# Rounding two regions of SBUF up to 32 bytes instead of 512

## The edit

The start of the weight ring and that of the arena are rounded up to the next multiple of 32 bytes instead of 512, and the padding tensors shrink accordingly. `whi` then begins at 32,896, 128 bytes past a multiple of 512, and the arena at 75,328, 64 past. The small tensors between them (`vec`, `con` and others) move down by 384 bytes and those behind the arena by 448. `wraw` stays where it was. No instruction is added, removed or reordered.

```diff
         wraw = fixed("wraw", [P, RAW, BLK])
-        fence = nc.sbuf_base
-        ring_at = (fence + 511) // 512 * 512
-        fixed("split_ring", [P, (ring_at - fence) // 4 + 2 * SPL * BLK])
+        ring_at = (nc.sbuf_base + 31) // 32 * 32
+        fixed("split_ring", [P, 2 * SPL * BLK])
         whi, wlo = (nc.alloc_sbuf_tensor_at(n, [P, SPL, BLK], F32R, offset=ring_at + 4 * j * SPL * BLK)
                     for j, n in enumerate(("whi", "wlo")))
...
         NT = 74
         fence = nc.sbuf_base
-        fixed("arena", [P, (fence + 511) // 512 * 128 - fence // 4 + NT * T])
-        off0 = (fence + 511) // 512 * 512
+        fixed("arena", [P, NT, T])
+        off0 = (fence + 31) // 32 * 32
```

## What the kernel has to compute

```python
def reference(x, c, ..., norm_f_2):
    x = first_block(x, c, ...)                    # RWKV-7 + MLP, attention + MLP
    return second_block(x, c_2, ctx_2, ...)       # mLSTM, Fourier mixer

def sq_relu_mlp(h, w_up, w_down):
    return jnp.square(jax.nn.relu(h @ w_up)) @ w_down

def wkv7_scan(r, decay, k, v, a_vec, b_vec):      # in each head, over the tokens
    S = S * w_t + (S @ a_t) b_t^T + v_t k_t^T
    y_t = S @ r_t

def fourier_branch(hmod, w_in, w_out):
    u, z = jnp.split(hmod @ w_in, 2, axis=-1)
    f = jnp.fft.fft2(u.reshape(groups), axes=(1, 3), norm='ortho').real
    return (f * jax.nn.silu(z)) @ w_out
```

## The kernel as it stood

| | before |
|---|---|
| time, median of 3 | 3289.23 us (3288.45 to 3290.86) |
| the profiled execution's own time | 3290.86 us |
| its span in the profile | 3289.0 us |
| TensorE matmul busy | 2911.5 us, 89% |
| VectorE busy | 1512.3 us, 46% |
| ScalarE busy | 775.4 us, 24% |
| GpSimd busy | 1416.5 us, 43% |
| moved by DMA | 345.11 MB, mean 105 GB/s |

### Its profile

One profiled execution on the slowest core, in us unless ns is written; L12 is line 12 of the kernel. 1 busy time (PEld: TensorE's weight loads), 2 busy tenths in 40 slices (PEclk: granted clock), 3 DMA queues, 4 the chain that ended last, 5 costly groups with the idle time before them and its releaser, 6 DMA issues. The chain is left out here.

```text
span 3289.0 us, 38185 instructions
## 1 busy us (share of the span) xinstructions
PE 2911.5 (89%) x15104; PEld 2231.9 (68%) x15104; DVE 1512.3 (46%) x2216; ACT 775.4 (24%) x1391; POOL 1416.5 (43%) x362
## 2 busy tenths in 40 slices
PE   4994778999999998889999999999749889999998
PEld 4772577788878863347888886766514377778777
DVE  5317667665521115643655173342258757410361
ACT  4433321311110232222211132212223212111210
POOL 3750004677767700006777632421200067654474
PEclk9995978999999956669999989999869999999999
DMA  4220225566522200003655212221122152221121
GB/s 202 99 77 0 76 63 225 185 230 228 193 77 103 90 13 0 0 13 122 236 208 214 103 71 77 90 81 75 75 77 90 45 217 90 90 93 55 61 89 64
DMA packets 81155, 345.11 MB, mean 105 GB/s; under 512 B 26360, under 2 KB 38648, under 8 KB 43520
## 3 DMA queue, kind: packets, MB, share of 16 engines
q1 hardware_dynamic: 65472, 238.90, 20.0%
q10 hardware_dynamic: 15552, 104.34, 8.6%
HBM read 312.79 MB, written 30.41 MB: 104 GB/s over the span
## 5 line engine op out<-in xcount | busy, mean ns | idle before, releaser
L485 POOL TENSOR_TENSOR whi<-wraw,con_sb 128x2048 fp32r<-128x2048 f32 x170 | 612.4, 3603 | 1829.4 <-PE ps L541 1412.5
L487 POOL TENSOR_TENSOR wlo<-wraw,whi 128x2048 fp32r<-128x2048 f32 x170 | 803.2, 4725 | 13.3
L541 PE MATMUL ps<-hh,whi 128*128 128x512 f32 x952 | 373.3, 392 | 9.8 <-DVE hl L1734 5.0
L541 PE MATMUL ps<-hh,wlo 128*128 128x512 f32 x952 | 371.6, 390 | 0.0
L541 PE MATMUL ps<-hl,whi 128*128 128x512 f32 x952 | 371.5, 390 | 0.0
L541 PEld LDWEIGHTS ps<-hh,whi 128*128 128x128 f32 x952 | 179.5, 189 | 47.7 <-DVE hl L1734 5.4
L1937 DVE TENSOR_TENSOR midl<-rsq,midh 128x512 fp32r<-128x512 f32 x64 | 155.5, 2435 | 113.3 <-ACT midh L1899 113.3
L541 PEld LDWEIGHTS ps<-hh,wlo 128*128 128x128 f32 x952 | 179.4, 188 | 37.7
L541 PEld LDWEIGHTS ps<-hl,whi 128*128 128x128 f32 x952 | 179.5, 189 | 37.2
L541 PE MATMUL ps<-midh,whi 128*128 128x512 f32 x512 | 199.9, 390 | 0.0
L541 PE MATMUL ps<-midh,wlo 128*128 128x512 f32 x512 | 199.3, 389 | 0.0
(11 more groups left out here) (402 smaller groups left out, 5570.2 us busy)
## 6 DMA issues: line engine op xcount, KB each, us to landing
wraw<-wst SPq DMA_DIRECT2D x174, 1024.0 KB, 4.8
cond_w<-wcond ACTq DMA_DIRECT2D x68, 1024.0 KB, 4.9
first_w<-wcond SPq DMA_DIRECT2D x8, 1024.0 KB, 20.4
mod_w<-wcond SPq DMA_DIRECT2D x8, 1024.0 KB, 14.5
d_v<-ssb ACTq DMA_DIRECT2D x4, 1536.0 KB, 5.0
d_s<-ssb ACTq DMA_DIRECT2D x4, 1536.0 KB, 5.0
sld<-d_s SPq DMA_DIRECT2D x4, 1536.0 KB, 6.6
vld<-d_v SPq DMA_DIRECT2D x16, 384.0 KB, 3.4
```

The lines of the kernel that those rows point to most:

```text
L485: pool.tensor_tensor(whi[:, s], wraw[:, f], C("zero").broadcast_to([P, BLK]), ALU.add).then_inc(sem("w_high"), 1)
L487: pool.tensor_tensor(wlo[:, s], wraw[:, f], whi[:, s].bitcast(F32), ALU.subtract).then_inc(w_split, 1)
L541: o = e.matmul(ps[:, b, :nt], w[:, k, mc], x[:, k0 + k, t0:t0 + nt], start=first and k == 0 and j == 0, stop=final and k == nk - 1 and j == 2)
```

## Timing with the edit

New time over old: 1.0129, so slower.

| | before | after |
|---|---|---|
| time, median | 3290.05 us (3288.45 to 3292.08) | 3330.93 us (3326.58 to 3333.15) |
| the profiled execution's own time | 3290.86 us | 3336.37 us |
| its span in the profile | 3289.0 us | 3334.6 us |
| TensorE matmul busy | 2911.5 us | 2953.7 us |
| mean granted clock of TensorE | 0.900 | 0.901 |

The kernel became slower: the ratio is 1.0129, with a 95% interval of 1.0115 to 1.0141. The profiled execution after lies 5.4 us above the median, so the span grew by 45.6 us where the median grew by 40.9. In the stretch from 700 to 1000 us, in the first MLP, the granted clock is 0.98 in both traces. Lines of the changed kernel are numbered one lower.

A forecast was written before the change was run, and what follows sets the result against it. The prediction took TensorE, busy for 89% of the span, to bound the kernel. Its terms, matmuls 0, VectorE 0 and large transfers 0, left the time at 3,289 us, with a range of 3,277 to 3,306 us.

The forecast's parts named there:

- TensorE bounds the span, and the change can act only through durations at new addresses: Whole kernel: TensorE is busy for 89% of the span; no instruction is added or removed, so only single durations can change.
- The term of the matmuls is zero: TensorE matmuls: 0 change, since for those on dtok and ucs minimum and median differ by 1 or 2 ns.
- VectorE and the transfers of weight blocks: zero: VectorE reads (hpad 755 ns, x 749 ns) and weight-block transfers (wraw 4.8 us, cond_w 4.9 us): 0 change.
- The way to a slower time was the small transfers in the RWKV inverse: Transfers through d_blk, d_inv, d_turn, 35 us for both halves: a third longer gives about 3,301 us; chance of slower 0.21.
- the rivals: Outcomes other than the same time: faster, chance 0.13; slower, chance 0.21, most strongly through small transfers in the RWKV inverse.

## Looking back

### Why the prediction was wrong

The main cause of the 41 us (3290.05 to 3330.93 us) is that the weights and the activations no longer begin at the same place modulo 512 bytes. TensorE's products of rounded (fp32r) weights and activations then run at a slower rate: 233.4 instead of 227.1 ns for 512 columns, 7,896 times. It is the distance between the two addresses that counts, not where either lies. With both regions moved 64 bytes off a multiple of 512 the kernel took 3292.4 us, against 3289.2 for the kernel before, measured beside it. With only the region of the activations moved so it took 3308.7 us, and with only the ring of the weights moved, to 64 or to 128 bytes past a multiple of 512, 3328.2 and 3326.9 us.

- **TensorE bounds the span, and the change can act only through durations at new addresses.** Both right. The order of the work and the idle time ahead of the products stayed as they were, and the products account for 44.7 of the 45.6 us that the span of the profiled execution grew by.
- **The term of the matmuls is zero.** This step failed: it was 49.2 us for the products of 512 columns, less 4.5 us for those of 256. It was inferred from the matmuls on dtok and ucs, most of whose rows begin off any multiple of 512 and whose durations hardly vary. Those matmuls are of plain float32. The timeline of the kernel before has

```profile
2970.83 1.68 PE L3080 MATMUL ps<-dtok,ucs 128*128 128x257 f32 x7
```

  seven of them in 1.68 us, so (1.68 - 0.38) / 6 = 0.217 us for 257 columns, 0.84 ns a column. The products of the weight blocks need 227.1 / 512 = 0.44 ns a column. So the rows came from matmuls that take columns at half the rate. They say nothing of the faster form, which makes up most of the span. The shape column calls both f32; that whi is fp32r is seen in the row where GpSimd writes it, here in the kernel before:

```profile
L485 POOL TENSOR_TENSOR whi<-wraw,con_sb 128x2048 fp32r<-128x2048 f32 x170 | 612.4, 3603 | 1829.4 <-PE ps L541 1412.5
```

  That the matmuls on dtok did not change (medians of 378 and 379 ns before, 380 and 379 after) is no test by itself, since both of their operands lie in the arena and move together. Other plain float32 products are a test: their weights lie in wraw, which stayed 128 bytes past a multiple of 512, and their activations (qx) in the arena, so the change takes their distance from +128 to +64. Before, then after:

```profile
L2447 PE MATMUL ps<-qx,wraw x64: 379/538/593, 2029.6 to 2369.3; 128*128 128x256 f32 x32, 128*128 128x512 f32 x32
```
```profile
L2446 PE MATMUL ps<-qx,wraw x64: 379/538/593, 2061.6 to 2401.5; 128*128 128x256 f32 x32, 128*128 128x512 f32 x32
```

  From start to start those of 512 columns take 429 ns (median) in both traces, and so do the plain products of kx and qx, which both lie in the arena at distance 0. So at these three distances the form that the prediction looked at shows nothing of what slowed the other.
- **What was compared was each operand's own address.** In the kernel before, all weights and activations of the fast form lie at distance 0 modulo 512, so its trace has no second case of what the change does. The median of 389 ns for those products meant that nothing had varied, not that variation is free.
- **VectorE and the transfers of weight blocks: zero.** Right. The reads of hpad went from 755 to 754 ns, and the transfers of weight blocks stayed at 4.8 us.
- **The way to a slower time was the small transfers in the RWKV inverse.** They did grow: those into d_blk from 2.9 to 3.6 us each, by a quarter, and those from d_inv and d_turn by 0.6 and 0.7 us. But the stretch that holds them hardly did. From the first product on ksq to the first of the output projection it is 540.0 - 240.5 = 299.5 us in the kernel before (instructions that touch con_sb, then whi):

```profile
L1060 PE MATMUL ps<-con_sb,ksq x64: 353/353/367, 240.5 to 253.9; 128*128 128x2 f32 x64
```
```profile
L541 PE MATMUL ps<-hh,whi x952: 389/389/794, 540.0 to 3173.8; 128*128 128x512 f32 x191
```

  and 545.0 - 245.1 = 299.9 us in the kernel after:

```profile
L1059 PE MATMUL ps<-con_sb,ksq x64: 353/353/366, 245.1 to 258.6; 128*128 128x2 f32 x64
```
```profile
L540 PE MATMUL ps<-hh,whi x952: 393/394/796, 545.0 to 3217.7; 128*128 128x512 f32 x191
```

  So the danger that was named cost at most some 0.4 us of the 45.6, and the real one was not among the rivals.

### What to carry to other kernels

A term of 0 for thousands of equal instructions needs a row of the same form at the other setting. Here 6.2 ns too little on each of 7,896 products was nearly the whole error, and the comparison had been drawn from matmuls at half the rate. Where two regions feed TensorE with fp32r products of 512 columns, place them alike modulo 512 bytes: 64 bytes off in both was as good as 0 in both, and 64 off in one alone cost 0.7% or 1.2%. Whether 512 is the true period was not tried: the four distances here would fit a smaller one, such as 256, as well.

### What the runs showed of the hardware

The rate of TensorE's fp32r products depends on the address of the weights relative to that of the activations: 227.1 ns for 512 columns at distance 0, 229.5 at -64, 232.6 at +128 and 233.4 at +64, all at a mean granted clock of 0.900 or 0.901. Plain float32 products of 512 columns took 429 ns at 0, +64 and +128 alike. For 256 columns of fp32r the order turns round, with 125.1 ns in the kernel before and 121.2 in the kernel after. In a third of these the two operands have changed parts, the weights streaming past loaded activations, so the distance of the loaded operand from the streamed one is -64 there: they went from 124.1 to 122.0 ns, the other two thirds from 125.6 to 120.7.

Each product streams one operand past a 128 by 128 piece of the other, which is loaded ahead of it. The dependence may be tied to these loads, which run beside the products, but no run isolates that. The timeline of weight loads shows one beginning with each product and lasting 0.19 us of its 0.23, here in the kernel after:

```profile
810.25 0.19 PEld L540 LDWEIGHTS ps<-midl,whi 128*128 128x128 f32 x1
810.48 0.19 PEld L540 LDWEIGHTS ps<-midh,wlo 128*128 128x128 f32 x1
```

They begin with the products at 810.25 and 810.48 and read the weights of the product after. The Trainium skill, in "TensorE: Matmul & The Clock Gate", section "Part 2: What happens when you issue a matmul", says that the engine has two independent read ports, one for the streamed operand and one for the weights. The trace agrees that both reads run at once; the rate of the fp32r form nevertheless depends on where the two operands lie to each other, so independent ports do not mean an unaffected rate. The same page of the Trainium skill gives, in "Back-to-back issue gap", N / 2.4 + 2.5 ns for products by themselves, which makes an estimate of 216 ns for 512 columns, and about 131 ns for 512 columns in a stream of weight loads and products. This trace agrees with neither; the measured 227.1 and 233.4 ns decide here.

With only the rest wlo or only the rounded part whi moved by 64 bytes, the product by wlo was the slowest both times (235.3 and 233.9 ns) and its neighbours were slower than 227 ns too. That fits neither a product slowed by its own weights alone nor one slowed by the load beside it alone. What exactly meets what stays open.
